# Splitting a weight tile earlier, interleaving residual adds with operand splits, and moving two transposes behind the first matmuls of a block

### What is the reference?

```python
def swiglu(x, w_gu, w_down):
    gate, up = jnp.split(x @ w_gu, 2, axis=-1)
    return (jax.nn.silu(gate) * up) @ w_down
...
x = x + 0.5 * swiglu(rms_norm(x, ffn1_norm[l]), ffn1_w_gu[l], ffn1_w_down[l])
h = rms_norm(x, mix_norm[l]) @ a_w_in[i]
...
x = x + jnp.concatenate([o_a, o_m], axis=-1) @ w_out[l]
x = x + 0.5 * swiglu(rms_norm(x, ffn2_norm[l]), ffn2_w_gu[l], ffn2_w_down[l])
```

### What was edited?

Three things are changed. VectorE splits tile 1 of the next block (`w_lo(tile0 + 1)`) ahead of the residual adds, at the end of the block before, where it stood in the middle or at the end of the seam. The adds of quarters 2 and 3 are interleaved with the low parts of quarters 0 and 1, where all four adds stood first. In the feed-forward blocks the transposes of quarters 2 and 3 are issued after the first 12 matmuls, where they stood ahead of all matmuls.

```diff
--- before.py
+++ after.py
@@ -1236,19 +1236,18 @@
                     hidden_lo(s)
                     if early:
                         early(s)
+                w_lo(n0 + 3 * STEPS + 1)
 
             def after_ffn(prev, name):
 
-                for u in range(4):
-                    add_ffn(prev, u)
+                add_ffn(prev, 0)
+                add_ffn(prev, 1)
                 turned_lo(name, 0)
+                add_ffn(prev, 2)
                 turned_lo(name, 1)
-                if name.startswith("ffn"):
-                    w_lo(tile0[name] + 1)
+                add_ffn(prev, 3)
                 turned_lo(name, 2)
                 turned_lo(name, 3)
-                if not name.startswith("ffn"):
-                    w_lo(tile0[name] + 1)
 
             def add_pairs(prev, u):
                 half, tb = divmod(u, 2)
@@ -1261,16 +1260,14 @@
 
             def after_pairs(prev, name):
 
-                for u in range(4):
-                    add_pairs(prev, u)
+                add_pairs(prev, 0)
+                add_pairs(prev, 1)
                 turned_lo(name, 0)
+                add_pairs(prev, 2)
                 turned_lo(name, 1)
-                if name.startswith("ffn"):
-                    w_lo(tile0[name] + 1)
+                add_pairs(prev, 3)
                 turned_lo(name, 2)
                 turned_lo(name, 3)
-                if not name.startswith("ffn"):
-                    w_lo(tile0[name] + 1)
 
             def rs_row(k):
                 dve.wait_ge(S["rs_ps"], k + 1)
@@ -1524,6 +1521,7 @@
             dve.wait_ge(S["hi_ready"], 4 * version["out0"] + 4)
             heads_lo(3).then_inc(S["act_ready"], 1)
             w_lo(n0 + 22)
+            w_lo(n0 + 23)
 
             def angles():
 
@@ -1681,6 +1679,7 @@
             w_lo(n0 + 8)
             ml_lo(4)
             ml_lo(5)
+            w_lo(n0 + 9)
 
             def mixer_early(s):
 
@@ -1862,6 +1861,7 @@
             dve.wait_ge(S["hi_ready"], 4 * version["out2"] + 4)
             nc.vector.scalar_tensor_tensor(out=XL[:, 6:8, :], in0=pairs(bank(6)), scalar=SUBG[:, 0:1], in1=XH[:, 6:8, :],
                                            op0=ALU.mult, op1=ALU.subtract).then_inc(S["act_ready"], 1)
+            w_lo(n0 + 14)
             dve.wait_ge(S["x_scaled"], 2)
 
             ffn(4, "ffn4", lambda: after_pairs("out2", "ffn4"), lambda: inverse("ffn4"))
@@ -1957,6 +1957,9 @@
                             last = wide(bank(gu_bank(s, tb)), 4 * g + k, tb, n, k * 512, g == 0 and k == 0, g == 1 and k == 3)
                         if tb == 0 and g == 1:
                             last.then_inc(S["gu_ps"], 1)
+                        if tb == 0 and g == 0 and s == 0:
+                            turn(name, 2)
+                            turn(name, 3)
                     last.then_inc(S["tile_used"], 1)
 
                 def turn_hidden(s):
@@ -1984,9 +1987,6 @@
                 if name == "ffn0":
                     turn(name, 0)
                     turn(name, 1)
-                if name.startswith("ffn"):
-                    turn(name, 2)
-                    turn(name, 3)
                 gate_up(0, 0)
                 gate_up(0, 1)
                 for s in range(1, STEPS):
```

### Where does the old version spend its time?

The page is one execution under the profiler, slowest core; times in us unless marked ns, Lnnn a source line. Parts: engine busy times, 40 slices in busy tenths (PEclk is TensorE's granted clock), DMA queues, the critical chain, the costliest instruction groups (busy, mean ns, idle before and its releaser), DMA issues.

```text
span 1398.9 us, 17372 instructions
## 1 busy us (share of the span) xinstructions
PE 1345.3 (96%) x7310; PEld 1125.4 (80%) x7310; DVE 769.6 (55%) x974; ACT 695.3 (50%) x937; POOL 5.1 (0%) x12
## 2 busy tenths in 40 slices
PE   6999999999989999999999989999999998999998
PEld 5888888879868888888787877788888896788887
DVE  4544457775446545564453457554454786644553
ACT  6444448763535444465443465555444845544442
POOL 0000000000000000000000000000000000000000
PEclk9999999999989999999999999999999998999999
DMA  7555535332127555545344522465555442355551
GB/s 286 194 182 192 196 122 209 126 117 93 61 68 275 189 199 184 181 180 179 126 177 150 195 97 104 147 217 193 196 181 181 150 151 91 121 185 198 188 181 61
DMA packets 34398, 228.10 MB, mean 163 GB/s; under 512 B 3664, under 2 KB 5968, under 8 KB 7824
## 3 DMA queue, kind: packets, MB, share of 16 engines
q1 hardware_dynamic: 32352, 218.30, 43.6%
q0 software_dynamic: 976, 6.03, 1.2%
q10 hardware_dynamic: 992, 2.66, 0.5%
HBM read 224.87 MB, written 2.10 MB: 162 GB/s over the span
## 4 chain that ended last, share of the span: by engine, by line
PE 88%; DVE 7%; ACT 3%; issue 1%; DMA 1%; SPq 0%; DVEq 0%; ACTq 0%
PE ps L1936 25%; PE ps L1938 25%; PE ps L1937 25%; PE ps L1875 7%; PE ps L1968 2%; DVE w_lo_part L1172 1%; DVE x_lo L1187 1%; ACT w_hi_part L450 1%; PE ps L398 1%; PE ps L399 1%; PE ps L400 1%; DMA w_raw<-in_tiles 1%; DVE arena L1740 1%; PE ps L1886 0%; PE ps L2093 0%
## 5 line engine op out<-in xcount | busy, mean ns | idle before, releaser
L1172 DVE TENSOR_TENSOR w_lo_part<-w_raw,w_hi_part 128x2048 fp32r<-128x2048 f32 (+1 forms) x208 | 472.4, 2272 | 408.5 <-ACT w_hi_part L450 408.3
L450 ACT ACTIVATE w_hi_part<-w_raw 128x2048 fp32r<-128x2048 f32 (+1 forms) x208 | 395.3, 1900 | 344.0 <-PE ps L1938 332.2
L1936 PE MATMUL ps<-w_hi_part,x_hi 128*128 128x512 f32 (+2 forms) x1152 | 452.6, 393 | 17.0 <-DVE x_lo L1187 9.2
L1938 PE MATMUL ps<-w_hi_part,x_lo 128*128 128x512 f32 (+2 forms) x1152 | 443.9, 385 | 0.0
L1937 PE MATMUL ps<-w_lo_part,x_hi 128*128 128x512 f32 (+2 forms) x1152 | 443.3, 385 | 0.0
L1936 PEld LDWEIGHTS ps<-w_hi_part,x_hi 128*128 128x128 f32 x1152 | 219.2, 190 | 59.3 <-issue 16.0
L1938 PEld LDWEIGHTS ps<-w_hi_part,x_lo 128*128 128x128 f32 x1152 | 218.9, 190 | 43.6
L1937 PEld LDWEIGHTS ps<-w_lo_part,x_hi 128*128 128x128 f32 x1152 | 219.3, 190 | 39.9
L1936 PE MATMUL ps<-w_hi_part,h_hi_part 128*128 128x512 f32 x456 | 183.0, 401 | 0.0
L1938 PE MATMUL ps<-w_hi_part,h_lo_part 128*128 128x512 f32 x456 | 178.9, 392 | 0.0
L1937 PE MATMUL ps<-w_lo_part,h_hi_part 128*128 128x512 f32 x456 | 178.4, 391 | 0.0
(11 more groups left out here) (358 smaller groups left out, 903.3 us busy)
## 6 DMA issues: line engine op xcount, KB each, us to landing
w_raw<-in_tiles SPq DMA_DIRECT2D x204, 1024.0 KB, 4.8
arena<-in_w_ukv POOLq DMA_DIRECT2D x1, 1536.0 KB, 11.4
arena<-in_w_dkv POOLq DMA_DIRECT2D x1, 1280.0 KB, 5.9
w_raw<-in_tiles SPq DMA_DIRECT2D x2, 536.0 KB, 3.7
x_res<-in_x SPq DMA_DIRECT2D x2, 512.0 KB, 4.5
arena<-in_mem ACTq DMA_DIRECT2D x1, 1024.0 KB, 10.1
bias_rows<-arena POOLq DMA_DIRECT2D x1, 1024.0 KB, 6.2
out_t<-t SPq DMA_DIRECT2D x4, 256.0 KB, 2.5
```

What stands on the lines that cost most here:

```text
L450: nc.scalar.activation(WH[:, n % RING, 0:w], RAW[:, n % RING, 0:w], ACT.Copy).then_inc(S["w_hi"], 1)
L1172: nc.vector.tensor_tensor(WL[:, n % RING, 0:w], RAW[:, n % RING, 0:w], WH[:, n % RING, 0:w], ALU.subtract).then_inc(S["w_split"], 1)
L1936: nc.tensor.matmul(o, a_hi, w_hi, start=start, stop=False, skip_group_check=True)
L1938: return nc.tensor.matmul(o, a_lo, w_hi, start=False, stop=stop, skip_group_check=True)
```

### How fast was the old version?

| | |
|---|---|
| time, median of 3 runs | 1400.73 us (1398.89 to 1401.09) |
| the profiled execution's own time | 1400.73 us |
| its span | 1398.9 us |
| PE (TensorE matmul) busy | 1345.3 us, 96% |
| DVE (VectorE) busy | 769.6 us, 55% |
| ACT (ScalarE) busy | 695.3 us, 50% |
| POOL busy | 5.1 us |
| mean granted TensorE clock | 0.987 |
| PE's share of the chain that ended last | 88% (DVE 7%, ACT 3%) |

### Did it help?

The kernel now needs 0.9% more time.

The changed kernel takes 1414.34 us (median of 4 runs, 1410.28 to 1415.05) beside 1399.81 us of the kernel before in the same comparison: a ratio of 1.009, 95% interval 1.0061 to 1.0118. It is slower. All eight runs of the changed kernel lie between 1407.9 and 1415.1 us, with a mean of 1412.4.

A forecast was written before the change was run, and what follows sets the result against it. TensorE was taken to bound the kernel; seam costs 3 x 1.35 + 0.3 + 1.1 + 2 x 2.4 + 1.1 = 11.3 us, less some two absorbed, gave 1410 us, 1403 to 1415 with 8 chances in 10.

The forecast's parts named there:

- The early split delays the first residual add, and TensorE stands still at transpose 0: At seams: the add of quarter 0 ends at 605.9, its transpose used to start at 604.79; TensorE stalls about 1.1 us.
- the two where the split was said to do no harm: Seams into ffn4, where the split fits in earlier (cost 0.3 us), and ain, where the tile is narrow (1.1).
- Transposes 2 and 3 cost their time once they stand behind the first matmuls: Feed-forward seams: two thirds of 1.60 us of transposes now stand inside the busy stretch and add 1.07.
- The prediction's 0.8 of earlier start: Feed-forward seams: without the stall at transpose 0, the start would gain 0.8 us.
- ffn0: Start of ffn0: the two transposes filled a wait and now cost 1.1 us.
- The seams into the mixers: Into bin and in2, low parts delay adds 2 and 3 and their transposes: 2.4 us each, stall included; into ain 1.1.
- absorption: In the mixers, later waits for VectorE absorb some two microseconds of the summed loss.
- The strongest way to the other side: Mixers: VectorE, rid of a 2.29 us split, is early for later waits; about 1397 us; faster by over 0.2%: 0.08.

The follow-up runs named there:

- the feed-forward blocks' part: Interleaved adds and moved transposes at the feed-forward blocks only, no early split, adds first at the mixers, against the kernel before: 1399.3 us, ratio 1.0007.

### Why was the prediction right, and where its terms were off?

The prediction said that the change makes the kernel slower by putting waits and work on TensorE's path at the seams between blocks, and summed 11.3 us of them, less about two that later waits would absorb. The kernel went from 1399.8 to 1414.3 us. **The main cause is what was predicted: new waits of TensorE's transposes for the residual adds (eleven, 12.0 us, where there were none), and transposes moved out of a wait into a busy stretch.** Not all of the 14 us is that: with the granted clock taken off, the change costs 9.2 us by the two profiles and 11.2 by the means of all runs. Its three parts, each run alone and counted in the same two ways, cost 5.1 and 4.3 us (the early split), 3.6 and 5.1 (the feed-forward blocks' part), 2.6 and 2.3 (the order at the mixers' seams). The rest is the clock, which the prediction left out.

- **The early split delays the first residual add, and TensorE stands still at transpose 0.** Right. At the seam shown (ffn1 to ffn2), the high part of the next block's tile 1 starts 4.0 us before transpose 0 could run (606.64 for 610.63), but high part (1.92 us on ScalarE), low part (2.29 on VectorE) and the first add (0.69) take 4.9. The stall was predicted at 1.1 us at five seams. TensorE was idle for 0.90 to 0.92 us at those five, and for nothing at the two where the split was said to do no harm; transpose 0 starts 1.1 us late by it, and with only the early split the blocks behind a stall took 1.13 to 1.15 us more. With only the early split the kernel took 1405.1 us for 1400.8; the whole change without it took 1407.9 for 1414.3. Alone it costs most in time. With the clock taken off, it and the feed-forward blocks' part are of like size, and leaving it out of the whole saves 2.4 us by the profiles and 4.8 by the means, so what it costs depends in part on the rest. TensorE runs matmuls and transposes in the order of its queue: the last quarter's six matmuls started only at 611.95, behind the stalled transpose at 611.54, in the kernel in which VectorE's split ended at 610.88. The Trainium skill, page "TensorE: Matmul & The Clock Gate", section "The mechanism", states that matmuls are strictly first in, first out, without reordering, and the trace agrees.
- **Transposes 2 and 3 cost their time once they stand behind the first matmuls.** Right in kind, a little too dear. They were charged 1.07 us. Their row is 1.04 us long there, but the matmul behind them starts 0.79 us after they do, and with only these moved each block took 0.90 to 0.92 us more: the first matmul's wait grew from 0.47 to 1.47 us and nothing started earlier. Only the interleaved adds shorten that wait, to 0.71. The prediction's 0.8 of earlier start against 1.07 of added work, a net loss near 0.3 at a seam without a stall, was measured at 0.13 to 0.23.
- **ffn0 was mis-sized**: 1.1 us predicted, 2.4 measured. The transposes cost about 0.9, as said. But ScalarE's high parts of quarters 2 and 3 now wait for them, and behind them in ScalarE's queue stand the norm and the next splits, 5 us later than before (the high part that began at 27.62 us now begins at 32.72). The hidden values come late for TensorE, a new wait of 0.9 us at 37.8 us that delays it by 1.1. At the other blocks the same delay found slack. The last 0.4 us are probably not the change's: TensorE starts at half clock, this lasted to 22.0 us for 21.2 in the profiles compared, and two kernels that leave ffn0 as it was lag there by 0.86 and -0.24 us too. So ffn0 costs near 2.
- **The seams into the mixers.** Those into bin and in2 were given 2.4 us each and the one into ain 1.1, with about two microseconds off for absorption, 3.9 in all. The waits are there: 1.16 to 1.45 us for each of transposes 2 and 3. But much of it was an exchange for waits that the first matmuls had before, and a mixer's later wait for VectorE shrank by 1.5 us. With 1.7 us taken off for each further half-clock stretch, the stretches of the kernel that begin at these three seams add 0.4, 2.6 and -0.3 us, 2.8 in all. The order at the three mixers' seams alone took 1401.9 us for 1400.9. This term was too large, as that of ffn0 was too small.
- **What the prediction left out is the clock.** In the two profiles the changed kernel has 13 stretches of 3.4 us at half clock where the kernel before has 10, which is 5.1 of the 14.3 us between them. Over all runs the estimate is 1.3 us more lost to the clock, and the median of the four compared runs (1414.3) lies above the mean of all eight (1412.4). So 1410 became 1414. That the forecast came this near is partly luck: the terms that were off had opposite signs, and nothing in it bounded the clock. My first explanation, that the waits at the mixers' seams bring the clock down, does not hold: with those waits alone the granted clock was as before (0.987 in the mean, and 10 half-clock stretches in the profile). The kernels with moved transposes and without those waits had a higher clock, 0.989 to 0.991 in the mean, and that hid their cost: the feed-forward blocks' part alone took 1399.3 us for 1400.9, although its profile, with the half-clock stretches taken off, is 3.6 us longer. Why the clock's drops disappear there, in mixers that the part does not touch, and come back in company with the mixers' order (0.986) is not settled. It was seen and not explained.
- **The strongest way to the other side**, that VectorE, early by one split of 2.29 us in each mixer, gives back more than the seams cost, did not come: it gave 1.0 us in ain and 1.5 in in2.

### What carries over to other kernels?

On an engine that is busy 96% of the time and takes its queue in order, ask of every moved operation what stands right behind it: filling VectorE's idle time with a 2.29 us split cost TensorE 1.1 us at each of five seams (0.9 of it idle), because a 0.69 us add was due within it. Moving work out of a wait gains only if the wait ends earlier for it; otherwise the wait stays and the work is paid again. And when parts of a change are timed one by one, count the stretches at half clock in each profile with them: the feed-forward blocks' part alone took 1399.3 us for 1400.9 and looked free, but it had 7 such stretches for 10, and costs 3.6 us with them taken off. The mean clock of a run is a rough guide for this, since its record can miss the slow start: in the kernel before, time x clock varies by 5 us from run to run.

### What did the runs show of the hardware?

- The granted clock fell from 1.00 to 0.50 (from 2.4 to 1.2 GHz) for 3.4 to 10.2 us in mixers of a kernel whose TensorE is busy 96% of the time. In the two places shown, TensorE had been partly idle just before (busy 1.17 and 0.66 of 2 us; 0.88 and 1.56 of 2 us). But a like idle moment (0.44 of 2 us) passed without a drop, and one kernel differs from run to run: the changed one took 1407.9 us at a mean clock of 0.990 and 1415.1 us at 0.984.
- The times of one kernel lie in steps: of the 43 runs of the kernel before that stand beside the experiments, fourteen lie between 1396.5 and 1397.9 us, all at 0.988, and the others, but one, between 1400.6 and 1403.0 at 0.985 or 0.987. A difference of 0.2% between two kernels can be such a step. Why a run falls on one step or another is not shown; the mean clock does not decide it alone (the one run at 0.990 took 1398.5 us).
- TensorE starts at half clock, and the record of the granted clock can miss it. In all eight profiles the first matmuls of 512 columns are 0.43 us apart and later ones 0.23; the change comes at 20.4 to 22.9 us. Seven records begin only there, so that the granted clock reads 1.00 while a matmul takes 0.63 us (0.39 later); the eighth begins at 10.2 us and shows 0.50 from 13.6 to 20.4. TensorE came out of ffn0 0.9 us later than in the kernel before with only the early split, and 0.2 us earlier with only the mixers' order, though neither changes how ffn0 begins.
